# A shorter halo for a streaming encoder trunk on eight cores: three query chunks and 62 recurrence tokens, with another guard

**Trace summary.** How to read it: one execution, slowest core, us unless ns; L and a number is a source line. 1 busy time by engine, 2 the same in 40 slices (tenths; PEclk the granted TensorE clock), 3 DMA queues, 4 the chain that set the end, 5 groups by cost and what they waited for, 6 DMA issues and landing times.

```text
span 671.7 us, 11563 instructions; the slowest of 8 cores (659.5 to 671.7 us)
## 1 busy us (share of the span) xinstructions
PE 583.8 (87%) x4688; PEld 549.2 (82%) x4688; DVE 418.8 (62%) x762; ACT 292.7 (44%) x563; POOL 11.5 (2%) x14
## 2 busy tenths in 40 slices
PE   6568865687889899999999979889997799999992
PEld 3357763466779899999999879889997799999992
DVE  4452766232389889899898666666995645533332
ACT  5351453542355555555555678971243132111122
POOL 1010100010000000000000000000000000000000
PEclk9678977689859899999999969998998899999997
DMA  8977301788846979799666425278956989999901
GB/s 231 336 271 255 140 0 53 225 285 271 264 155 211 322 274 302 252 305 322 209 189 221 156 63 168 88 239 278 316 215 235 330 292 319 332 340 289 303 22 34
DMA packets 36251, 153.02 MB, mean 228 GB/s; under 512 B 3937, under 2 KB 5473, under 8 KB 30050
## 3 DMA queue, kind: packets, MB, share of 16 engines
q1 hardware_dynamic: 36194, 152.24, 69.6%
HBM read 151.70 MB, written 0.52 MB: 227 GB/s over the span
## 4 chain that ended last, share of the span: by engine, by line
PE 70%; DVE 12%; ACT 9%; DMA 6%; issue 2%; DVEq 0%; ACTq 0%; SPq 0%
PE ps L445 27%; PE ps L454 15%; PE ps L1535 8%; PE ps L1530 6%; DMA w_raw<-in_w 4%; PE ps L515 3%; PE ps L649 3%; DVE w_hi_lo L415 2%; PE ps L598 2%; PE ps L531 1%; ACT unit_probs L1195 1%; ACT w_hi_lo L410 1%; DMA ada_late_raw<-in_ada 1%; DVE ada_late_acc L584 1%; ACT L657 1%
## 5 line engine op out<-in xcount | busy, mean ns | idle before, releaser
L445 PE MATMUL ps<-in_hi_lo,w_hi_lo 128*128 128x234 f32 (+3 forms) x1488 | 196.3, 294 | 23.8 <-DVE w_hi_lo L415 8.0
L445 PEld LDWEIGHTS ps<-in_hi_lo,w_hi_lo 128*128 128x128 f32 x1488 | 190.3, 207 | 27.6 <-issue 9.3
L415 DVE TENSOR_TENSOR w_hi_lo<-w_raw,w_hi_lo 128x1024 fp32r<-128x1024 f32 x96 | 115.4, 1223 | 41.5 <-ACT w_hi_lo L410 41.5
L410 ACT ACTIVATE w_hi_lo<-w_raw 128x1024 fp32r<-128x1024 f32 x100 | 102.4, 1048 | 18.6 <-DMA w_raw<-in_w 10.5
L454 PE MATMUL ps<-in_full,w_late 128*128 128x130 f32 x832 | 100.4, 279 | 3.2 <-DVE in_full L675 3.2
L454 PEld LDWEIGHTS ps<-in_full,w_late 128*128 128x128 f32 x832 | 97.8, 194 | 3.5 <-issue 3.3
L1574 ACT ACTIVATE ua<-ps,vec 128x232 f32<-128x232 f32 (+1 forms) x44 | 22.0, 501 | 137.8 <-PE ps L454 63.9
L1535 PE MATMUL ps<-g_hi_lo,w_hi_lo 128*128 128x232 f32 x528 | 64.2, 278 | 2.2 <-DVE g_hi_lo L1606 2.2
L1535 PEld LDWEIGHTS ps<-g_hi_lo,w_hi_lo 128*128 128x128 f32 x528 | 62.2, 196 | 2.6 <-issue 2.5
L1616 DVE SCALAR_TENSOR_TENSOR ua<-ps,vec,ua 128x232 f32<-128x232 f32 (+1 forms) x44 | 17.7, 402 | 43.5 <-ACT ua L1574 43.3
L1530 PE MATMUL ps<-g_full,w_late 128*128 128x128 f32 x352 | 42.5, 275 | 0.0
(11 more groups left out here) (204 smaller groups left out, 655.9 us busy)
## 6 DMA issues: line engine op xcount, KB each, us to landing
w_raw<-in_w SPq DMA_DIRECT2D x108, 512.0 KB, 5.7
w_late<-in_w SPq DMA_DIRECT2D x82, 512.0 KB, 8.6
ada_raw<-in_ada_rows SPq DMA_DIRECT2D x20, 1024.0 KB, 10.5
ada_raw<-in_ada SPq DMA_DIRECT2D x16, 1024.0 KB, 7.6
ada_late_raw<-in_ada SPq DMA_DIRECT2D x12, 1024.0 KB, 7.5
x<-in_x_first SPq DMA_DIRECT2D x2, 640.0 KB, 6.7
out<-x SPq DMA_DIRECT2D x2, 256.0 KB, 2.4
vec<-in_vec SPq DMA_DIRECT2D x1, 176.0 KB, 9.2
```

Of the source, the lines that this page charges most:

```text
L410: act.activation(w_hi[n % W_RING], self.raw(n), ACT.Copy).then_inc(self.hi_ready, 1)
L415: eng.tensor_tensor(w_lo[n % W_RING], self.raw(n), w_hi[n % W_RING].bitcast(F32), ALU.subtract).then_inc(ready, 1)
L445: ins = pe.matmul(ps, a[s][:, k], b[:, k, cut], start=(k == 0 and j == 0), stop=(k == KT - 1 and j == 2))
```

**Old kernel.**

| what | value |
|---|---|
| times of 3 runs | 665.36, 668.80, 687.18 us; median 668.8 us |
| profiled execution | 673.35 us, span of its slowest core 671.7 us |
| PE, PEld busy | 583.8 us (87%), 549.2 us (82%) |
| DVE, ACT busy | 418.8 us (62%), 292.7 us (44%) |
| HBM read | 151.70 MB, 227 GB/s over the span |

**Task.**

```python
CHUNK = 64; WINDOW = 128; REC_HEADS = 8; REC_K = REC_V = 128; D_FF = 2816; CONV_W = 3

def sliding_window_attention(h, positions, w_in, w_out, sinks):
    # a query chunk sees its own chunk and the one before; each head has a sink
    scores = jnp.einsum("bnqkgd,bnskd->bnkgqs", q, kb) * (ATTN_HEAD_DIM ** -0.5)
    m = jnp.maximum(jnp.max(scores, axis=-1, keepdims=True), sink)
    p = jnp.exp(scores - m)
    probs = p / (jnp.sum(p, axis=-1, keepdims=True) + jnp.exp(sink - m))
    ...
def hgrn2(h, w_in, w_out, g_norm, lb):
    f = lb + (1.0 - lb) * jax.nn.sigmoid(fl)
    kk = 1.0 - f
    logf = jnp.log(f)
    def step(state, xs):
        G = jnp.cumsum(gt, axis=2)
        inter = jnp.einsum("bhtk,bhkv->bhtv", qt * jnp.exp(G), state)
        ...
        new_state = jnp.exp(G_last)[..., None] * state + einsum(kt * jnp.exp(G_last - G), vt)
        return new_state, inter + intra
    ...
def conv_ffn(h, w_in, conv_w, conv_b, w_out):
    u = h @ w_in
    up = jnp.pad(u, ((0, 0), (CONV_W - 1, 0), (0, 0)))
    u = sum(up[:, j:j + S] * conv_w[j] for j in range(CONV_W)) + conv_b
    return (jax.nn.silu(u[..., :D_FF]) * u[..., D_FF:]) @ w_out
```

**Modification.** The halo of the recurrence goes from 104 to 62 tokens (`SHORT` from 24 to 66), so the attention output projection takes 192 tokens in place of 234, and the first FFN and the forget gate 190 in place of 232. The attention takes three query chunks in place of four (a unit's NB = 8 score blocks of 128 x 128 become FIRST_NB = 6), and the input window is 256 tokens in place of 320. The guard no longer asks for a log decay of -128 over the halo; it takes the smallest absolute value of each row of the two halo states (two reductions of 128x1024) and asks that the decay over the halo, times 2^52, be at most that. Two semaphores go.

```diff
@@ -64,16 +64,18 @@
 HALOX = LOCAL + REACH
 Q_MOST = WIN - CHUNK
 CHUNKS_MOST = Q_MOST // CHUNK
-SHORT = 24
-FIRST_CHUNKS = LOCAL // CHUNK
-FIRST_WIN = LOCAL + CHUNK
+SHORT = BLOCK - CHUNK + REACH
+FIRST_CHUNKS = (WIN - BLOCK - CHUNK) // CHUNK
+FIRST_NB = 2 * FIRST_CHUNKS
+FIRST_WIN = CHUNK + FIRST_CHUNKS * CHUNK
 FIRST_OFF = WIN - FIRST_WIN
 FIRST_Q = FIRST_CHUNKS * CHUNK
 assert SHORT >= REACH and HALO + SHORT - REACH >= WIN - FIRST_Q
 RING_BLOCKS = CORES + 2
 
-LOG_GONE = -128.0
 LARGEST = 100.0
+ROUNDS_OFF = 2.0 ** 52
+LEAST = 2.0 ** -126
 
 C_COND = 0
 C_ADA_B = C_COND + KT
@@ -214,8 +216,7 @@
         return stack.enter_context(nc.sbuf_tensor(name, shape, dt))
 
     with ctx:
-        s_vec, s_ident, s_masks = sem("vectors_landed"), sem("identity_landed"), sem("masks_landed")
-        s_vec_rest = sem("vector_rest_landed")
+        s_vec, s_ident, s_vec_rest = sem("vectors_landed"), sem("identity_landed"), sem("vector_rest_and_masks_landed")
         s_ones, s_cond, s_lb = sem("constants_set"), sem("cond_ready"), sem("lower_bound_step")
         setup_sems = set(sems)
 
@@ -240,15 +241,15 @@
             x_wide = alloc(x_room, "x_wide", [P, KT, WIN])
         x_short = alloc(ctx, "x", [P, KT, FIRST_WIN])
         bias_win = alloc(ctx, "key_bias_windows", [P, FIRST_CHUNKS, P])
-        assert KT * WIN == KT * FIRST_WIN + FIRST_CHUNKS * P
+        alloc(ctx, "x_wide_rest", [P, KT * WIN - KT * FIRST_WIN - FIRST_CHUNKS * P])
         in_room = ExitStack()
         with in_room:
             in_wide = alloc(in_room, "in_hi_lo_wide", [P, KT, 2, WIN], F32R)
         in_room = ExitStack()
         with in_room:
             in_short = alloc(in_room, "in_hi_lo", [P, KT, 2, FIRST_WIN], F32R)
-            probsT1 = alloc(in_room, "unit_probsT", [P, NB * P])
-            assert KT * 2 * (WIN - FIRST_WIN) == NB * P
+            probsT1 = alloc(in_room, "unit_probsT", [P, FIRST_NB * P])
+            assert KT * 2 * (WIN - FIRST_WIN) >= FIRST_NB * P
 
         late_raw = [alloc(ctx, f"ada_late_raw{i}", [P, ADA_K, D]) for i in range(LATE_ADA_RING)]
         late_acc = [alloc(ctx, f"ada_late_acc{i}", [P, D]) for i in range(2)]
@@ -285,7 +286,7 @@
                 k1_raw, k1_swap, vT1, cos1, sin1 = (alloc(units, f"unit_{n}", [P, FIRST_WIN])
                                                     for n in ("k_raw", "k_swap", "vT", "cos", "sin"))
                 v1_win = alloc(units, "unit_v_windows", [P, FIRST_CHUNKS, P])
-                probs1 = alloc(units, "unit_probs", [P, 3, NB, P])
+                probs1 = alloc(units, "unit_probs", [P, 3, FIRST_NB, P])
                 xr = probs1[:].rearrange("p a b n -> p (a b n)")[:, 0:KT * FIRST_WIN]\
                     .rearrange("p (k n) -> p k n", k=KT)
                 row_max1, sink_exp1, neg_max1, row_sum1, inv_den1 = (
@@ -340,7 +341,9 @@
             early_state = alloc(rec, "early_state", [P, REC_HEADS, P])
             g_last = alloc(rec, "g_last", [P, 2, REC_HEADS])
             w_sq = alloc(rec, "v_weight_squares", [P, REC_HEADS])
-            viol = alloc(rec, "violations", [P, 4, REC_HEADS])
+            viol = alloc(rec, "violations", [P, 5, REC_HEADS])
+            least = alloc(rec, "least_state", [P, 2, REC_HEADS])
+            bound = alloc(rec, "dropped_bound", [P, 2, REC_HEADS])
             viol_sum = alloc(rec, "violation_sum", [P, 1])
 
         pair = [ctx.enter_context(nc.psum_tensor(f"ps{i}", [P, 1024], F32)) for i in range(4)]
@@ -707,7 +710,7 @@
 
             def sync_later(self, sp):
                 sp.dma_start(vec[:, C_CONV_W:], vec_in[:, C_CONV_W:]).then_inc(s_vec_rest, 16)
-                sp.dma_start(mask[:].rearrange("p l n -> p (l n)"), masks_in).then_inc(s_masks, 16)
+                sp.dma_start(mask[:].rearrange("p l n -> p (l n)"), masks_in).then_inc(s_vec_rest, 16)
 
             def sync_ident(self, sp):
                 sp.dma_start(ident[:], ident_in).then_inc(s_ident, 16)
@@ -1073,12 +1076,13 @@
                 return bank(t if t < T_Q + 4 else 2 + t % 2)
 
             def unit_scores(tp):
-                return pair[0][:].rearrange("p (v j k) -> p v j k", v=2, j=FIRST_CHUNKS)
+                return pair[0][:].rearrange("p (v n) -> p v n", v=2)[:, :, 0:FIRST_CHUNKS * P]\
+                    .rearrange("p v (j k) -> p v j k", j=FIRST_CHUNKS)
 
             def unit_turned():
-                return pair[2][:]
-
-            UNIT_OUT = bank(7)
+                return pair[2][:, 0:FIRST_NB * P]
+
+            UNIT_OUT = bank(7)[:, 0:FIRST_CHUNKS * P]
 
             def unit_pe(pe):
                 fresh = [0]
@@ -1121,7 +1125,7 @@
                     else:
 
                         pe.wait_ge(s_pc, tp)
-                    for b in range(NB):
+                    for b in range(FIRST_NB):
                         ins = pe.transpose(unit_turned()[:, b * P:(b + 1) * P], probs1[:, tp % 3, b], ident[:])
                     ins.then_inc(s_pT, 1)
 
@@ -1235,7 +1239,7 @@
                 for n in (T_K, T_V, T_Q, T_Q + 1):
                     copy_tile(n)
                 act.wait_ge(s_vT, 1)
-                act.activation(v1_win[:], bank(7).rearrange("p (c n) -> p c n", c=FIRST_CHUNKS), ACT.Copy)\
+                act.activation(v1_win[:], UNIT_OUT.rearrange("p (c n) -> p c n", c=FIRST_CHUNKS), ACT.Copy)\
                     .then_inc(s_vwin, 1)
                 ws.hi_to(act, T_Q + 4)
                 copy_tile(T_Q + 2)
@@ -1263,7 +1267,7 @@
                 ws.hi_to(act, T_AO + 1)
                 output_hi(3)
                 ws.hi_to(act, T_AO + 3)
-                act.wait_ge(s_vec_rest, 16)
+                act.wait_ge(s_vec_rest, 32)
 
             def ao_by_chunk(t, tp):
                 return t[:, 2 * tp:2 * tp + 2].rearrange("p t (j q) -> p j t q", q=CHUNK)
@@ -1332,7 +1336,8 @@
                     st.link(dve.tensor_tensor(inv_den1[i][:], row_sum1[i][:], sink_exp1[i][:], ALU.add))
                     st.link(dve.reciprocal(inv_den1[i][:], inv_den1[i][:]))
                     dve.tensor_tensor(probs1[:, i], probs1[:, i],
-                                      inv_den1[i][:].rearrange("p v j -> p (v j)").unsqueeze(2).to_broadcast([P, NB, P]),
+                                      inv_den1[i][:].rearrange("p v j -> p (v j)").unsqueeze(2)
+                                      .to_broadcast([P, FIRST_NB, P]),
                                       ALU.mult).then_inc(s_probs, 1)
 
                 def output_lo(tp):
@@ -1397,8 +1402,7 @@
                 output_lo(3)
                 ada.finish_job(dve, 5, COLS_LATE)
                 ws.lo_to(dve, T_AO + 3)
-                dve.wait_ge(s_vec_rest, 16)
-                dve.wait_ge(s_masks, 16)
+                dve.wait_ge(s_vec_rest, 32)
 
 
 
@@ -1665,7 +1669,7 @@
             s_eg, s_qd, s_out, s_osq, s_ss, s_ln, s_rms, s_y = (sem(f"rec_{n}") for n in (
                 "exp_G", "q_decayed", "out_ready", "out_squared", "square_sums", "square_logs", "rstd_ready",
                 "out_gated"))
-            s_viol, s_vsum, s_vdone = sem("violations_counted"), sem("violations_summed"), sem("flag_ready")
+            s_viol, s_vsum = sem("violations_counted"), sem("violations_summed")
             LN2 = float(np.log(2.0))
             GB, GC = G[:, 0], G[:, 1]
             kB, kC = kk[:, 0], kk[:, 1]
@@ -2008,7 +2012,7 @@
                     dve.tensor_tensor(y[:, cut], y[:, cut], gate[:, cut], ALU.mult).then_inc(s_y, 1)
                 if first:
                     dve.wait_ge(s_vsum, 1)
-                    dve.tensor_scalar(flag[:], FLAG_PS, 0.5, None, ALU.is_gt).then_inc(s_vdone, 1)
+                    dve.tensor_scalar(flag[:], FLAG_PS, 0.5, None, ALU.is_gt)
 
             def rec_out_ready(pe, k):
                 pe.wait_ge(s_y, k // PER + 1)
@@ -2019,9 +2023,12 @@
             def flag_dve(dve, st):
 
                 dve.wait_ge(sem("v_weights_squared"), H)
-                st.add(dve.tensor_scalar(viol[:, 0], GB[:, :, BLOCK - REACH], LOG_GONE, None, ALU.is_le))
-                st.add(dve.tensor_scalar(viol[:, 1], w_sq[:], LARGEST ** 2, None, ALU.is_le))
-                for i, cols in ((2, gain[:, 2 * KT:3 * KT]), (3, mod_col(1, 0))):
+                for i, now in enumerate((early_state, state)):
+                    st.add(dve.tensor_reduce(least[:, i], now[:], AX.X, ALU.min, apply_absolute_value=True))
+                st.link(dve.tensor_scalar(bound[:], g_last[:], LEAST, ROUNDS_OFF, ALU.max, ALU.mult))
+                st.add(dve.tensor_tensor(viol[:, 0:2], bound[:], least[:], ALU.is_le))
+                st.add(dve.tensor_scalar(viol[:, 2], w_sq[:], LARGEST ** 2, None, ALU.is_le))
+                for i, cols in ((3, gain[:, 2 * KT:3 * KT]), (4, mod_col(1, 0))):
                     st.link(dve.tensor_tensor(viol[:, i], cols, cols, ALU.mult))
                     st.link(dve.tensor_scalar(viol[:, i], viol[:, i], LARGEST ** 2, None, ALU.is_le))
                 st.link(dve.tensor_scalar(viol[:], viol[:], -1.0, 1.0, ALU.mult, ALU.add))
```

**Predicted.** Where most matmuls shorten, the prediction took TensorE's weight loads, not columns, as the bound; gains of 9 us (attention), 1 (input), 3 (norms, first FFN start) and 2.5 (recurrence) made about 15 us, giving 654 us, range 642 to 662.

**Effect.** New time over old: 1.018, so slower.

The kernel after takes 681.99 us at the median of 10 runs, the kernel before 669.95 us at the median of 10. The ratio is 1.018, with a 95% interval of 1.0145 to 1.0214: slower by 1.8%, though the interval reaches across 2%, and outside the range of 642 to 662 us. The profiled execution took 681.01 us, with spans of 656.8 to 679.1 us by core.

What follows compares the result with a forecast made beforehand.

Steps and rivals of the forecast that it cites:

- with fewer columns a weight-bound matmul takes the same 112 ns: TensorE-bound stretches, as in the first FFN: the weight load sets the floor, so 192 and 190 columns still take 112 ns.
- The steady first FFN gives nothing: Steady part of the first FFN, some 150 us: narrower matmuls were expected to save no time.
- 9 us in the attention: Attention: a quarter less work, about 2.3 us a unit, three units on the chain; about 9 us gained by 130 us.
- 1 us from the input: Input transfer: 0.26 MB less to load, claimed to give about 1 us.
- 3 us at the norms and the start of the first FFN: Norms and the VectorE-bound start of the first FFN: claimed to give 3 us.
- 2.5 us in the recurrence: Recurrence: its logs and halo products were claimed to give 2.5 us.
- The guard is hidden: Guard on VectorE: two reductions, 2.7 us with a small operation, fit in 3.3 us of idle time.
- a guard that fires: New guard: if it fires, ten more window programs run, over 7,000 us; slower by over 2% had chance 0.03.
- the case that columns, not weight loads, set the 112 ns: Narrowed matmuls: 1,776 would each lose some 18 ns, another 31 us, for about 624 us; no separate chance given.

**Why the prediction was wrong.**

The prediction said 654 us (642 to 662) where the kernel took 682, slower than before by 1.8%.

**The main cause: the narrower matmuls of the forget gate leave TensorE at half clock.** The step that failed was that with fewer columns a weight-bound matmul takes the same 112 ns, so that narrowing it costs nothing. At the full clock this is true: 112 ns for 190 and for 232 columns. But the step left out the clock itself; the sum had no term for it. The forget gate of the recurrence (eight weight tiles, multiplied with the halo and the own tokens) starts after 4 us in which TensorE waits for the norm, and then the granted clock is 0.50, which is 1.2 GHz. Before, 192 matmul records of 232 columns took 27.1 us on the slowest core, of which the last 17 us ran at the full clock; after, 192 records of 190 columns took 42.05 us, at half clock to the last one, with TensorE busy for all but 0.33 us. Over the eight cores that is 42.0 us in place of 26.5, and these 15.6 us outweigh the 12.1 us by which the gate starts earlier. With the gate's matmuls alone widened to 232 columns, by columns that nothing reads, the gate took 24.5 to 26.2 us on all eight cores and the kernel went from 1.018 to 0.991 of the time before. With the first FFN widened and the gate left at 190 columns, the gate stayed at half clock on all eight cores (ratio 1.014). So in the gate it is the width of the stream itself, not what ran ahead of it. The idle time ahead of the gate is not the cause either: 4.2 us before and 4.0 us after, and 4.0 us again where the widened gate ran fast. Nor is the moment at which it starts: with four chunks and 320 input tokens restored the gate started at 390.6 us on the slowest core, where that of the kernel before starts at 389.6, and took 42.05 us.

The Trainium skill, TensorE: Matmul & The Clock Gate, section "Part 1: The HAM clock gate (the "warmup" mystery)", says that TensorE's clock is gated by default to half and that a block which watches how busy the engine has been releases it. That the gate starts at half clock after an idle stretch agrees with the trace (0.50 in the first windows of both kernels). That busy time releases it doesn't follow here from the busy row of the profile: TensorE is busy for all but 0.33 us of 42 us and the clock stays at 0.50. The measurement decides: a busy row at 100% says that matmuls are in flight, and didn't tell the two streams apart.

**Why the profile of before didn't show the danger.** It had the signs: the gate ran at a mean spacing of 141 ns a record where the FFN had 112, and PEclk had a dip there. The prediction mentions neither. It asked only how long a matmul takes, not whether the clock would still be granted with fewer columns.

**The steady first FFN gives nothing: right at the full clock, but not all the time.** 24 down records take 2.68 us and 48 up records 5.36 us at 190 and 192 columns as at 232 and 234, and a record of one column took 105 ns in the kernel before, so the weight load sets the floor. The Trainium skill, TensorE: Matmul & The Clock Gate, section "LDWEIGHTS (loading the stationary operand)", gives a load the time of the weight's columns over 1.2 GHz; for 128 columns that is 107 ns, an estimate from that page of the skill, which agrees with the 105 to 112 ns of the trace at the full clock. What was missed is that the clock also falls at times inside the first FFN: from 216 to 229 us on the slowest core it is at 0.50, and 48 up records take 8.78 us in place of 5.46. Between 215 and 345 us the granted clock is 0.93 to 0.99 on the eight cores, where it was 0.99 to 1.00; on the slowest core, from the second down product to the gate, 5.9 us of the front's gain are lost. With both the FFN and the gate widened the clock is 1.00 there on all cores, and the kernel takes 660.6 us, ratio 0.986.

**9 us in the attention, 1 us from the input, 3 us at the norms and the start of the first FFN: about right.** The pieces of the attention shrank by a quarter or nearly (row maximum 1.23 to 0.96 us, exponents 3.19 to 2.42, output 1.98 to 1.50). On the slowest core the wait for weights after the attention starts 12.5 us earlier (117.41 in place of 129.96 us), where 10 us were forecast, and the second down product of the first FFN 13.4 us earlier, where 13 us were forecast; the three terms were not measured apart. With the three chunks and the smaller input undone, and all else as after the change, the kernel went from a ratio of 1.018 to 1.030, so they are worth a good 1%, less than the 13 us; the next paragraph shows where the rest is.

**A gain on the mean core is not one on the slowest.** The forecast was read from one core. With the three chunks and the smaller input undone, the mean of the eight spans is 681.5 us (median over three runs), with them 668.0 (over nine): 13.5 us. The slowest core gains only 7.5, from 686.6 to 679.1 us. The cores lie further apart in the kernels with the shorter front (attention and input): between the fastest and the slowest core there are 22.7 us after the change and 22 to 25 in the three kernels with widened matmuls, but 13.0 before the change and 14.3 with the front undone (medians over 3 to 10 runs). Why they do isn't shown.

**2.5 us in the recurrence: not seen.** From the end of the gate to the end of the span both kernels take about 254.9 us on the slowest core, and 254.2 and 253.8 us in the mean of the eight. ScalarE and VectorE have less to do there, but TensorE then waits for a weight tile, 9.81 us before and 9.36 us after, and a stretch of the recurrence's products ran at half clock (16 records in 2.88 us in place of 1.79).

**The guard is hidden: right.** Its two reductions take 1.20 and 1.21 us on VectorE, and VectorE is still idle for 2.4 us ahead of its next needed result, where it had 3.3. The general path didn't run.

**The other side.** The way to a slower kernel that the forecast named was a guard that fires; it would have cost milliseconds and had nothing to do with what came. The forecast also named the case that columns, not weight loads, set the 112 ns, with another 31 us of gain. By its own rows that price was too low: 42 of 232 columns are 20 ns of 112, and 1,776 matmuls 36 us. The runs exclude it, as 232 columns take no longer than 190 at the full clock. Columns did matter, but through the clock and the other way round.

What stays open: why the clock comes back after some 13 us in the first FFN at 190 and 192 columns, and within 9 us in the second FFN at 130, and doesn't in 42 us of the gate at 190. The first FFN mixes up and down products with single-column ones, the second multiplies in f32 without the split into high and low parts, and no run took this apart. Nor is it shown how much of the 1.4% that both widenings leave is held back by the wider spread of the cores: in that kernel's profiled execution the mean span is 646.9 us, 17.7 under that of before, and the slowest 657.3 us, 14.4 under, while the ratio of 0.986 is worth about 9.6 us.

**What to carry to other kernels.**

Where the weight load sets a matmul's time, cutting columns gives nothing, and it can cost: look at the granted clock of each stretch, and above all at those that start at half clock after a wait, before making their matmuls narrower. If a stretch is fully busy and at half clock for longer after a change, try giving it its columns back, even useless ones; here 42 of them a matmul in the gate were worth 2.7% of the kernel. Check at both clocks what a matmul costs: 112 ns a record at the full clock and 219 ns (42.05 us over 192) at half clock. Over one gate of 192 records that difference is worth more than all that the shorter front gave. And read the gain on all eight cores: the slowest sets the time.

**What the runs showed of the hardware.**

- In the forget gate (weights split into high and low parts, three products) a stream of weight loads and matmuls with TensorE busy throughout stayed at a granted clock of 0.50 for 42 us at 190 columns, on 8 of 8 cores, in three kernels (the one after, with the FFN widened, with the front undone). At 232 columns the clock was back at 1.00 within the gate on 8 of 8 cores, in three kernels (before, gate widened, both widened). Records of 130 columns of unsplit f32 in the second FFN had it back within 9 us (core 1, kernel after).
- At the full clock records of 1, 130, 190, 192, 232 and 234 columns took 105 to 112 ns each. At half clock those of 190 columns took 219 ns and 16 of a single column 3.26 us, 204 ns each, so the weight load slows down with the clock.
- The profile's busy row for TensorE was the same in both cases; only PEclk and the count of records in a window (16 in 3 us in place of 29) told them apart.
